# Output weights fetched by 128 columns, constants of two phases in one region, gate weights and rotary tables in the arena

**Trace summary.** How to read it: one execution, slowest core, us unless ns; L and a number is a source line. 1 busy time by engine, 2 the same in 40 slices (tenths; PEclk the granted TensorE clock), 3 DMA queues, 4 the chain that set the end, 5 groups by cost and what they waited for, 6 DMA issues and landing times.

```text
span 1949.4 us, 29504 instructions
## 1 busy us (share of the span) xinstructions
PE 1905.1 (98%) x11822; PEld 1373.2 (70%) x11822; DVE 750.3 (38%) x1838; ACT 510.1 (26%) x1153; POOL 88.4 (5%) x132
## 2 busy tenths in 40 slices
PE   7999999999899999999999999999999999999999
PEld 5777788885655677777467777888756556777763
DVE  2549333313555343311125574342244544333110
ACT  3142302014366321100112332121134662111000
POOL 0000201011200000000000011010111000000000
PEclk9999999989999999999999999999899999999999
DMA  7222301112411155344042141020224112553501
GB/s 251 79 65 67 90 24 28 40 49 91 150 56 33 53 161 175 112 133 124 1 160 82 44 113 44 23 45 28 64 77 156 44 33 84 163 163 90 199 12 38
DMA packets 183007, 167.75 MB, mean 86 GB/s; under 512 B 48656, under 2 KB 174018, under 8 KB 182294
## 3 DMA queue, kind: packets, MB, share of 16 engines
q1 hardware_dynamic: 178644, 147.79, 25.1%
q0 software_dynamic: 4064, 18.03, 2.5%
q10 hardware_dynamic: 162, 0.05, 0.0%
HBM read 151.34 MB, written 21.71 MB: 89 GB/s over the span
## 4 chain that ended last, share of the span: by engine, by line
PE 93%; DVE 3%; ACT 2%; issue 1%; DMA 0%; ACTq 0%; DVEq 0%
PE PS L837 64%; PE PS L777 6%; PE PS L1208 2%; PE PS L1221 2%; PE PS L1039 2%; PE PS L1057 1%; PE PS L1059 1%; PE PS L1277 1%; PE PS L1128 1%; PE PS L943 1%; PE PS L1150 1%; PE PS L1362 1%; PE PS L1287 1%; PE PS L1071 1%; PE PS L883 1%
## 5 line engine op out<-in xcount | busy, mean ns | idle before, releaser
L837 PE MATMUL PS<-hT,ring 128*128 128x288 f32 x3968 | 1057.9, 412 | 8.2 <-DVE arena L1925 3.7
L837 PEld LDWEIGHTS PS<-hT,ring 128*128 128x128 f32 x3968 | 730.1, 191 | 223.4 <-issue 28.6
L837 PE MATMUL PS<-zs,owr 128*128 128x288 f32 x768 | 212.4, 415 | 10.4 <-DVE arena L1805 7.4
L837 PEld LDWEIGHTS PS<-zs,owr 128*128 128x128 f32 x768 | 144.7, 193 | 53.6 <-DVE arena L1805 8.3
L777 PEld LDWEIGHTS PS<-con,arena 128*128 128x128 f32 (+5 forms) x934 | 107.2, 139 | 70.6 <-issue 44.4
L777 PE MATMUL PS<-con,arena 128*128 128x128 f32 (+5 forms) x934 | 143.6, 279 | 13.0 <-DMA arena<-in_nsa_k_norm 11.3
L837 PE MATMUL PS<-arena 128*128 128x512 f32 (+1 forms) x320 | 124.8, 593 | 2.1 <-issue 2.1
L1466 ACT ACTIVATE sg<-PS 128x288 f32<-128x288 f32 x96 | 38.7, 403 | 301.3 <-PE PS L837 301.3
L1809 DVE SCALAR_TENSOR_TENSOR mpr<-sg,PS 128x288 f32<-128x288 f32 x64 | 29.1, 454 | 208.7 <-PE PS L837 206.1
L837 PEld LDWEIGHTS PS<-arena 128*128 128x128 f32 (+1 forms) x320 | 52.7, 179 | 71.1 <-issue 70.9
L1769 DVE SCALAR_TENSOR_TENSOR arena<-arena,par 128x512 f32<-128x512 f32 x192 | 99.5, 518 | 6.8
(11 more groups left out here) (283 smaller groups left out, 1693.3 us busy)
## 6 DMA issues: line engine op xcount, KB each, us to landing
ring<-in_w_in SPq DMA_DIRECT2D x54, 1024.0 KB, 5.3
arena<-in_cache_nsa_kv SPq DMA_DIRECT2D x128, 192.0 KB, 2.7
ring<-in_w_in SPq DMA_DIRECT2D x32, 256.0 KB, 3.8
arena<-in_state_nsa_win SPq DMA_DIRECT2D x32, 256.0 KB, 3.4
arena<-in_cache_nsa_kv SPq DMA_DIRECT2D x128, 64.0 KB, 1.8
arena<-in_w_out SPq DMA_DIRECT2D x4, 2048.0 KB, 9.8
out_win_sample<-in_state_nsa_win POOLq DMA_DIRECT2D x2, 4032.0 KB, 22.6
arena<-in_x_prompt SPq DMA_DIRECT2D x8, 512.0 KB, 8.6
```

Source lines behind the costliest of these rows:

```text
L837: ins = mm(to, w, x, start=start, stop=stop, skip_group_check=True)
```

**Timings so far.**

| what | value |
|---|---|
| median of 3 runs | 1950.46 us (1946.57 to 1951.98) |
| the profiled execution, and its span | 1951.2 us, 1949.4 us |
| PE busy | 1905.1 us, 98% of the span |
| PE share of the chain that ended last | 93% (64% at the dense matmuls of L837) |
| DVE, ACT, POOL busy | 38%, 26%, 5% |
| DMA moved | 167.75 MB, mean 86 GB/s |
| 1 MB load of `ring`, from issue to landing | 5.3 us median, 54 loads |
| longest wait of PE for anything | 11.3 us, once, at the start; no other group of waits is over 7.4 us |

**Task.**

```python
D_MODEL = 1024; SEQ = 512; DEPTH = 2; DEC_BATCH = 8; DEC_SEQ = 8; PAST_LEN = 1024
def hybrid_layer(x, ...):
    h = rmsnorm(x, norm_g).astype(x.dtype)
    proj = h @ w_in
    ...
    u, lru_buf_new = causal_conv(lru_x, lru_buf, lru_conv_w, lru_conv_b)
    lru_seq, lru_h = rg_lru(u, lru_h0, lru_wa, lru_ba, lru_wx, lru_bx, lru_lam)
    out_lru = (lru_seq.astype(x.dtype) * jax.nn.silu(lru_z)) @ w_lru_out
    q = rope(rmsnorm(nsa_q.reshape(B, T, NSA_HEADS, NSA_HD), q_norm), pos) * (NSA_HD ** -0.5)
    ...
    o_nsa = (bg[:, :, 0] * o_cmp + bg[:, :, 1] * o_slc + bg[:, :, 2] * o_win).reshape(B, T, NSA_WIDTH)
    out_nsa = (o_nsa.astype(x.dtype) * jax.nn.silu(nsa_z)) @ w_nsa_out
    ...
    o_dn, dn_S = gated_delta(dq, dk, dv, g, beta, dn_S0.astype(f32))
    out_dn = (o_dn.astype(x.dtype) * jax.nn.silu(dn_z)) @ w_dn_out
    mg = jax.nn.sigmoid(merge_g.astype(f32)).reshape(B, T, N_BRANCH, D_MODEL)
    merged = mg[:, :, 0] * out_lru + mg[:, :, 1] * out_nsa + mg[:, :, 2] * out_dn
    y = merged.astype(x.dtype) @ w_out
    return x + y.astype(x.dtype), (rows, win_state, lru_h, lru_buf_new, dn_S, dn_buf_new)
```

**Change tried.**

- `owr` keeps two slots, but a slot holds 128 columns (256 KB); there are 24 loads a layer in place of 12. Each is freed by its own column.
- `con` is smaller: the delta rule's and attention's constants share one region. Attention's are fetched in each layer after the last step of the sample delta rule (`b_vm`), the delta rule's again before layer 1. `cos` and `sin` lie in the arena (`ROT0`) and are fetched per layer; the cache pages that follow there wait for `qk_ok` (rotary done), where `st_ok` stood.
- `wab` (gate weights of the LRU) lies in the arena and is cleared again before layer 1.
- In SyncE's order, the output loads stand after the input loads in pairs, as below.

```diff
@@ -68,15 +68,19 @@
                     ("qn", 1), ("kn", 3), ("on", 1)])
 
 CON, NCON = layout([
-    ("ident", P), ("eps", 1), ("pairs", P), ("fold", NSM), ("sum", 32), ("sum2", 32), ("spread", P), ("cos", T), ("sin", T),
+    ("ident", P), ("eps", 1), ("pairs", P), ("fold", NSM), ("sum", 32), ("sum2", 32), ("spread", P),
+    ("U", P), ("R", P), ("Um", P), ("Us", P), ("Rs", P), ("Ums", P), ("lev", 7 * P), ("bmask", DEC_BATCH),
     ("poolz", NPB + 4 * (PAGES - 1)), ("poolp", 4 * KV * NCB), ("hmask", KV),
-    ("U", P), ("R", P), ("Um", P), ("Us", P), ("Rs", P), ("Ums", P), ("lev", 7 * P),
     ("causal", 4 * P), ("cmask", 4 * NCB), ("cvalid", 4), ("rsum", P), ("sel", 4 * P), ("gmask", NG),
-    ("newm", 4 * T_S), ("winm", DEC_SEQ), ("bmask", DEC_BATCH), ("pairm", 2), ("blkno", NSEL),
+    ("newm", 4 * T_S), ("winm", DEC_SEQ), ("pairm", 2), ("blkno", NSEL),
+    ("cos", T), ("sin", T),
 ])
 
 
 NFIRST = CON["sum"][0]
+CON_DN, CON_ATT, CON_ROT = CON["U"][0], CON["poolz"][0], CON["cos"][0]
+NCONS = CON_DN + max(CON_ATT - CON_DN, CON_ROT - CON_ATT)
+ROT0 = WAB0 = 28096
 
 
 def constants():
...
@@ -211,9 +215,9 @@
 SLOTS = ([(kind, c) for kind, n in (("lx", 4), ("lz", 4), ("dc", 12), ("q", 4), ("kv", 6), ("nz", 4), ("dz", 4)) for c in range(0, n, GT)]
          + [("mg", 8 * br + j) for br in (0, 2, 1) for j in range(0, 8, GT)])
 SLOT_OF = {(kind, c + t): (g, t) for g, (kind, c) in enumerate(SLOTS) for t in range(GT)}
-OW_OF = {8 * br + j: (4 * i + j // GT, j % GT) for i, br in enumerate((0, 2, 1)) for j in range(8)}
+OW_OF = {8 * br + j: 8 * i + j for i, br in enumerate((0, 2, 1)) for j in range(8)}
 PARTS = [4 if kind in ("q", "nz") else 1 for kind, _ in SLOTS]
-NS, NO = len(SLOTS), 12
+NS, NO = len(SLOTS), 24
 
 
 def slot_done(g):
@@ -223,7 +227,7 @@
 
 
 def ow_done(o):
-    return o // NO * N_ALL + LAST[("ow", 8 * (0, 2, 1)[o % NO // 4] + GT * (o % 4) + GT - 1)]
+    return o // NO * N_ALL + LAST[("ow", 8 * (0, 2, 1)[o % NO // 8] + o % 8)]
 
 
 def taken(n, who):
@@ -237,7 +241,7 @@
 
 
 def ow_landed(o):
-    return 16 * sum(2 if m % NO >= 8 else 1 for m in range(o + 1) if m % OWR == o % OWR)
+    return 16 * sum(2 if m % NO >= 16 else 1 for m in range(o + 1) if m % OWR == o % OWR)
 
 
 def first_col(kind, c):
...
@@ -303,17 +307,16 @@
         def sb(name, shape, dt=F32):
             return ctx.enter_context(nc.sbuf_tensor(name, shape, dt))
 
-        con = sb("con", [P, NCON])
+        con = sb("con", [P, NCONS])
         hT = sb("hT", [P, KT_M, T])
         zs = sb("zs", [P, 12, T])
         ring = sb("ring", [P, RING, KT_M, GW])
-        owr = sb("owr", [P, OWR, 4, GW])
+        owr = sb("owr", [P, OWR, 4, P])
         sg = sb("sg", [P, 2, HALF])
         mpr = sb("mpr", [P, 2, HALF])
         arena = sb("arena", [P, NARENA])
         par = sb("par", [P, NPAR])
         dnp = sb("dnp", [P, 2 * DN_H])
-        wab = sb("wab", [P, 2, 4, P])
         gtok = sb("gtok", [P, NTILE, NSM])
         cst = sb("cst", [P, 16, 27])
         lst = sb("lst", [P, 4, 9])
@@ -335,6 +338,10 @@
         def C(name, n=None, rows=P, k=0):
             at, size = CON[name]
             n = size if n is None else n
+            if at >= CON_ROT:
+                return arena[0:rows, ROT0 + at - CON_ROT:ROT0 + at - CON_ROT + n]
+            if at >= CON_ATT:
+                at -= CON_ATT - CON_DN
             return con[0:rows, at + k * n:at + (k + 1) * n]
 
         def prm(name, k=0):
@@ -357,6 +364,7 @@
         xn = [arena[:, XN0 + k * D_MODEL:XN0 + (k + 1) * D_MODEL] for k in range(2)]
         dump = arena[:, DU0:DU0 + D_MODEL]
         wout = arena[:, WO0:WO0 + KT_M * D_MODEL].rearrange("p (j n) -> p j n", j=KT_M)
+        wab = arena[:, WAB0:WAB0 + 8 * P].rearrange("p (k c n) -> p k c n", k=2, c=4)
         wsm = area(A_HEAD, "wsm").rearrange("p (j n) -> p j n", j=KT_M)
         prow = area(A_HEAD, "prow")[0:NPAR]
         lext = area(A_LRU, "ext").rearrange("p (c t) -> p c t", c=4)
@@ -553,7 +561,7 @@
 
             def out_weights(n):
                 l, o = divmod(n, NO)
-                br, jj = (0, 2, 1)[o // 4], o % 4
+                br, jj = (0, 2, 1)[o // 8], o % 8
                 dst = owr[:, n % OWR]
                 if n >= OWR:
                     sp.wait_ge(s["pj"], ow_done(n - OWR))
...
@@ -614,18 +622,24 @@
                 out_weights(l * NO)
                 out_weights(l * NO + 1)
                 weights(l * NS + 19)
+                sp.wait_ge(s["b_vm"], past["b_vm"] + DN_H)
+                sp.dma_start(con[:, CON_DN:CON_DN + CON_ROT - CON_ATT], dram["con"][:, CON_ATT:CON_ROT]).then_inc(s["con_in"], 16)
+                sp.dma_start(arena[:, ROT0:ROT0 + NCON - CON_ROT], dram["con"][:, CON_ROT:]).then_inc(s["con_in"], 16)
                 weights(l * NS + 20)
                 weights(l * NS + 21)
                 out_weights(l * NO + 2)
-                sp.wait_ge(s["st_ok"], past["st_ok"] + 1)
+                out_weights(l * NO + 3)
+                sp.wait_ge(s["b_out"], l * 32 + 32)
                 sp.wait_ge(s["dn_ok"], past["dn_ok"] + 1)
+                sp.wait_ge(s["qk_ok"], past["qk_ok"] + 2)
                 cached_keys(0)
                 window_keys(0)
                 cached_values(0)
                 window_values(0)
                 for g in (22, 23, 24):
                     weights(l * NS + g)
-                    out_weights(l * NO + g - 19)
+                    for o in range(2):
+                        out_weights(l * NO + 2 * (g - 20) + o)
                 sp.wait_ge(s["a_p"], past["a_p"] + N_UNIT)
                 window_keys(1)
                 window_values(1)
@@ -640,14 +654,18 @@
                         for b in (2 * k2 + 2, 2 * k2 + 3):
                             window_values(b)
                     weights(l * NS + 25 + k2)
-                    out_weights(l * NO + 6 + k2)
+                    for o in range(2):
+                        out_weights(l * NO + 10 + 2 * k2 + o)
                 sp.wait_ge(s["s_pv"], past["s_pv"] + DEC_BATCH // 2)
                 w_out = at_layer("w_out", l).rearrange("a (j p) c -> p (a j) c", p=P)
                 for g in (29, 30):
                     weights(l * NS + g)
-                    out_weights(l * NO + g - 19)
+                    for o in range(2):
+                        out_weights(l * NO + 18 + 2 * (g - 29) + o)
                     sp.dma_start(wout[:, :, (g - 29) * 512:(g - 28) * 512], w_out[:, :, (g - 29) * 512:(g - 28) * 512])\
                         .then_inc(s["wo_in"], 16)
+                out_weights(l * NO + 22)
+                out_weights(l * NO + 23)
                 if l == 0:
                     for k in range(4):
                         sp.dma_start(xr[k], dram["x_prompt"][0, k * P:(k + 1) * P, :]).then_inc(s["xr_in"], 16)
@@ -659,6 +677,8 @@
                 if l + 1 < DEPTH:
                     parameter_rows(sp, l + 1)
                     small_weights(l + 1)
+                    sp.dma_start(con[:, CON_DN:CON_ATT], dram["con"][:, CON_DN:CON_ATT]).then_inc(s["con_in"], 16)
+                    sp.wait_ge(s["zero"], 3 + l)
                     states_and_gates(l + 1)
                     weights((l + 1) * NS)
                     weights((l + 1) * NS + 1)
@@ -677,7 +697,7 @@
 
         @block.gpsimd
         def _(pool):
-            pool.memset(wab[:], 0.0).then_inc(s["zero"], 1)
+            pool.memset(wab, 0.0).then_inc(s["zero"], 1)
             pool.memset(gtok[:], 0.0).then_inc(s["zero"], 1)
             for l in range(DEPTH):
                 past = so_far(l)
...
@@ -764,9 +784,11 @@
                                 .then_inc(s["kv_out"], 16)
 
                 pool.wait_ge(s["kv_out"], l * KV_OUT + KV_OUT)
-                pool.sem_inc(s["kvo_ok"], 1)
                 pool.wait_ge(s["lo_out"], l * LO_OUT + LO_OUT)
                 pool.wait_ge(s["b_out"], l * 32 + 32)
+                if l + 1 < DEPTH:
+                    pool.wait_ge(s["s_pv"], past["s_pv"] + DEC_BATCH // 2)
+                    pool.memset(wab, 0.0).then_inc(s["zero"], 1)
 
 
         @block.tensor
@@ -801,9 +823,8 @@
                                  for j in range(KT_M)]
                     elif kind == "ow":
                         br = c // 8
-                        o, t = OW_OF[c]
-                        o += l * NO
-                        if t == 0 and h == 0:
+                        o = OW_OF[c] + l * NO
+                        if v == FIRST[("ow", c)]:
                             pe.wait_ge(ow_in[o % OWR], ow_landed(o))
                         if c % 8 == 0 and h == 0:
                             if br == 1:
...
@@ -2048,6 +2070,7 @@
                 dve.wait_ge(s["bm_ok"], past["bm_ok"] + 10)
                 dve.wait_ge(s["silu_ok"], past["silu_ok"] + 4)
                 mul(zs[:, 8:12], zs[:, 8:12], dc[:, 0:4]).then_inc(s["dn_ok"], 1)
+                dve.wait_ge(s["con_in"], CON_IN * (l + 1))
                 for landed_rows, n, m in (("nk_sw", 4, 7), ("nq_sw", 0, 4)):
```

(27 more changed lines are left out.)

**Effect.** New time over old: 1.0357, so slower.

The changed kernel took 2019.84 us (median of 4 runs, 2017.43 to 2021.4) against 1950.68 us before: a ratio of 1.0357, 95% interval 1.0338 to 1.0377, so 3.6% slower. The profiled execution's span went from 1949.4 to 2019.3 us, 69.9 us more.

The account below looks back on a forecast made before the run. The prediction took TensorE to bound the kernel and summed 1950.5 + 43 (DeltaNet output loads) + 5 (attention branch) - 1 (smaller first fetch) = 1997 us, with a range of 1976 to 2012 us.

Parts of the forecast that it names:

- That TensorE bounds the kernel and a late weight load is paid in full: Whole kernel: TensorE is busy nearly throughout, so every microsecond an output column waits for its weights adds to the time.
- That the constants cost nothing: Constants fetched per layer: they were expected to land before their users, with no time added for them.
- The 1 us of gain: Start of the kernel: the smaller first fetch may save 1 us.
- That in three stages a layer the load goes out just as it is needed, and that one stall gives the next no lead: DeltaNet columns: output load issued at 720.37, its unit starting at 719.90; both sides hang on the same value product.
- 6 x 7.2 = 43 us: DeltaNet columns' late output loads: three stages a layer, two layers, each 256 KB load taking 7 to 7.5 us.
- About 0.8 us is missing, three times a layer: 5 us.: Attention branch: the output load lands behind a 5.3 us ring load, about 1 us more, with its unit 5.6 us away.
- The strongest way to the other side: Output load lands within 2 us, lighter early DMA traffic offsets idling: about 1944 us; faster by over 0.3% had chance 0.03.

**Why the time went up, and where the prediction missed.**

The change made the kernel 3.6% slower, and the main cause is the place of one load in SyncE's order. With output slots of 128 columns in place of 256, the weights of the first DeltaNet column in three of the four stages of sample attention in each layer are issued only behind the next pair's cached values and a 1 MB load of gate weights, at the moment when TensorE needs them. In the changed kernel TensorE waited for them six times, 49.4 us in all, and ran the output unit after each wait (four matmuls) at or near half clock, 24.7 us for six units that take 12.6 at full clock. With nothing changed but that these loads were issued 20 to 24 us earlier, the kernel took 1961.77 us in place of 2019.84. The slots were as small in that run, so most of the loss is the lateness of these loads, and not their size or number.

- **That TensorE bounds the kernel and a late weight load is paid in full.** Right. TensorE's waits for output loads (58.4 us) and its slower output matmuls (10.7 us) make 69.1 of the 69.9 us between the spans.
- **That the constants cost nothing.** Right by themselves: with the constants' part alone the kernel took 1948.05 us, a ratio of 0.9995 (0.998 to 1.001). Whether they cost something beside the late output loads is open (see the end). The 1 us of gain that the forecast booked for the smaller first fetch can't be told from noise there.
- **That in three stages a layer the load goes out just as it is needed, and that one stall gives the next no lead.** Right: issued at 721.61 with TensorE ready at 722.0, and the six waits were 7.8 to 8.95 us long without shrinking. One reading on the way is off: the forecast had the cached values start 1.2 us after the end of the value product, and that is counted from the start of its last matmuls (699.29); from their end it is 0.75 us. The sum doesn't use it.
- **The term "6 x 7.2 = 43 us": this is the step that failed.** It was mis-sized twice, and measured 49.4 + 12.1 = 61.5 us.
  - *The landing.* The forecast shortened 8.3 us to 7 to 7.5 because the load has half the bytes. It took 7.9 to 9.1 us in the six stages, and the waits came to 49.4 us in place of 43. About half of the landing time is the 1 MB load queued ahead: with the output load issued just ahead of it, at the same point of the sequence, it landed in 3.9 to 4.5 us and the six waits fell to 21.4 us. How the other 4 us divide between the window and cache loads issued before, the load's own bytes and its packets isn't shown. The Trainium skill, "DMA: Bandwidth & Descriptors", section "Queues, rings and completion order", says that each DMA engine takes descriptors in ring order; by that rule a small load inherits the time of a large one ahead of it, and in the changed kernel 8.3 us for the 1 MB load with 8.7 us for the 256 KB behind it agree.
  - *The clock.* The forecast counted the wait and left out what an idle TensorE does afterwards. The granted clock was 1.00 before the stall and 0.50 for the unit after it, which took 4.18 us in place of 2.10. With the wait filled by 16 matmuls whose results are not used the clock stayed at 1.00, the unit took 2.21 us, and the kernel 2004.94 us. The Trainium skill, "TensorE: Matmul & The Clock Gate", section "HAM oscillation — how this bites in real kernels", says that a wait for a DMA can put the array back to its slow level so that the next work starts cold; the trace agrees. The forecast could have seen it: in the kernel before, both waits of 3.69 us for VectorE are followed by such a unit. The PE timeline and the stretch of the first of them, with a granted clock of 0.50 at a DMA share of 0.01, read

```profile
497.56 4.21 PE L837 MATMUL PS<-zs,owr 128*128 128x288 f32 x8 [3.69 <-DVE arena L1805]
```

```profile
497.50:501.80 4.30, 4.24 (x9) 3.10 (x10) 0.01 (x1) 0.00 (x0) 0.00 (x0) 0.50 0.01 4
```

- **"About 0.8 us is missing, three times a layer: 5 us."** Right in place and count, low in size. In the attention branch the first three pairs of columns of each layer waited, 1.0 to 1.5 us each, 7.1 us in all, and the fourth did not. (The forecast's own numbers, 5.3 + 1 - 5.6, give 0.7 us and not 0.8.) One output load a layer in the LRU branch, for which no wait was forecast, cost another 0.9 to 1.0 us. These 9.0 us are most of the 11 to 13 us left when the six long stalls are gone. After waits as short as these the next unit took about 2.2 us, so the clock was not lost.
- **What the miss of 22.8 us is made of.** 12.1 us for the clock, 6.4 us for the longer waits, 4.0 us for the short ones and 1 us for the gain that didn't show; they come to 23.5. Against this, one unit that ran at half clock before ran at full clock in the trace of the kernel after, 2.0 us, which is why the group of output matmuls grew by 10.7 us and not by 12.1. The account closes to about 1 us.
- **The strongest way to the other side**, a small load that lands within 2 us and is not held back, didn't happen: it needed 7.9 us or more, and 3.9 to 4.5 us even with the 1 MB load behind it.

Open: with only the output weights changed the kernel took 2011.76 us, and with the whole change 2019.84. The runs don't overlap (2016.15 us at most, 2017.43 at least), but the ratios to the kernel before, timed beside each, do (1.0305 to 1.0357, 1.0338 to 1.0377). In the two traces the waits for output loads, counted in the same way, come to 52.8 and 58.4 us, and the six units after the long waits to 22.1 and 24.7 us. Whether the constants' place in the order makes late output loads a little later wasn't tried by itself.

**What to carry to other kernels.**

When slots are made smaller, look at each load in the issuing engine's program order and ask what it now stands behind: halving a slot halves how far ahead the next load may go, and the order of issue has to follow. Price the load by what is queued ahead of it too, and not by its own bytes alone. And price a stall of TensorE as the wait plus a slow stretch that may follow it, here up to 2 us. Moving one load in each of six stages ahead of a wait was worth 58 us here, while moving it ahead of its neighbour in the queue was worth 25.

**What the runs showed of the hardware that was not expected.**

- How much of the clock a stall costs did not follow its length. After the changed kernel's six waits of 7.8 to 8.95 us the next unit took 3.88 to 4.18 us. With the output load issued just ahead of the 1 MB load, the six waits were 3.13 to 3.98 us long and the next unit took about 4.18 us each time; the granted clock read 0.50 and 0.51 in the stretches shown. So cutting the stall from 8.3 to 3.8 us saved the wait alone, and none of the 2 us behind it. After a wait of 1.74 us, in the kernel with filled waits, the unit took 2.21 us at 1.00.
- Nor did the same wait always cost the same. Every kernel has two waits of 3.69 us for VectorE at the same place of its two layers. The unit after them took 4.21 us both times in the kernel before, but 4.21 and 2.21 us in the changed kernel; in the traces of all the kernels it lies between 2.21 and 4.21 us. In the changed kernel's second, below, the granted clock read 1.00 through the wait and the unit.

```profile
1498.36 2.21 PE L858 MATMUL PS<-zs,owr 128*128 128x288 f32 x8 [3.69 <-DVE arena L1827]
```

- Sixteen extra matmuls in each of the six long waits, whose results nobody uses, made the changed kernel faster by 14.9 us (2004.94 us). About 11.5 us of that are the six output units, which no longer ran at half clock; in the stretch read, the granted clock stayed at 1.00 through a wait that had to be waited out anyway.
